# Issuing the stores of projected rows ahead of the load of weights on the sync engine's queue

## The chip, the cores and the metric

The kernel runs on one core of one Trainium2 chip. The metric is device time of one execution in microseconds (us); lower is better. All data are 32-bit floats; the matrix products are made of three passes over high and low parts of both operands.

## The reference

One step of a one-layer hybrid decoder over 1024 prompt tokens and 8 x 4 sample tokens, D = 1024. Cut to what the change touches:

```python
h = rmsnorm(x, g_mix)
proj = h @ w_in                       # q|k|v (1536), z (512), b, a (8 + 8), glu (1024)
qkv = silu(causal_depthwise_conv(concat([qkv_buf, qkv_in]), w_short))   # width 4
o, s_new = gated_delta_rule(l2norm(q), l2norm(k), v, g, beta, s0)       # chunks, a state per head
o = rmsnorm(o, g_o) * silu(z)
cv = silu(group_norm(causal_depthwise_conv(glu(...), w_dw) + b_dw))     # width 31
x = x + concat([o, cv]) @ w_out
```

Then a squared-ReLU MLP of width 4096, a gated per-layer embedding and a last norm. It also returns the recurrent states and the last rows that both convolutions need.

## The kernel before

Features lie on the 128 partitions, tokens along the free axis. The tokens are cut in two segments: s = 0 (512 prompt tokens) and s = 1 (512 prompt tokens and the 32 sample tokens). The work of TensorE (PE) is a list of jobs, JOBS (`plan`): a job is one block of 128 output columns of one projection, with 24 matmuls (8 blocks of the contraction, three passes: L1439). The order is: job 0 the logits ("ab") of s = 0, jobs 1 to 12 its q|k|v blocks, 13 to 20 its GLU blocks, 21 to 24 its z blocks; then job 25 the logits of s = 1, 26 to 29 its z blocks, 30 to 41 its q|k|v blocks, 42 to 49 its GLU blocks; then the output projection and the MLP. Each job has two slots h = 2j and 2j + 1 ("half jobs"). The table SIDE (`schedule`) gives each slot a list of side stages, and every engine's program walks the same slots in order and issues its own part of each stage. The engines meet by semaphores only.

The sync engine (SP) issues nearly all DMAs, in program order; an instruction of it that waits holds all that stand behind it. In an odd slot it calls `load_w` (L775) for the job three after the one that is running: 512 KB of weights into one of three buffers w_raw, after a wait until that running job's last matmul is done, since its weights lay in the same buffer. ScalarE (ACT) then makes w_hi (L1041, `split_hi`), VectorE (DVE) makes w_lo (L1791, `split_lo`).

A q|k|v block goes: PE to PSUM (two banks in turn); ACT copies it out twice (L1069 to raw, L1070 scaled to yb, which frees the PSUM bank); DVE adds the other three taps of the short convolution (L1873, L1874) into yb; ACT applies silu in place (L1204); SP stores yb to a DRAM buffer (`spill_qkv`, L780, 256 or 272 KB), waiting for that silu. A z block is copied out by ACT with silu (L1089) and stored by `spill_z`, which waits until ACT has emptied its PSUM banks. There are three buffers yb; `spill_plan` deals the blocks to them, so ACT's L1069 or L1089 of a later block waits until an earlier store from the same buffer has landed: blocks 0 and 2 of q|k|v share buffer 0, z block 3 of s = 1 and q|k|v block 1 share buffer 1, later blocks are three apart.

The stage that stores block j of q|k|v stands in slot 5 after the block's first, that is the second half of job j + 2; the store of a z block stands in the second half of the next job. All of these are odd slots, and in each of them SP issues the load first and the stages after it.

Other SP stages that the prediction speaks of: `load_qt` (L805) reads a tile of stored q|k|v rows back, after all twelve blocks have landed; `load_pairs` (L829, L832) reads the small matrices Lp that DVE inverts column by column (L2072, L2073); `store_inverses` (L836) and `load_inverses` (L846) bring the inverse back as block diagonals; `load_zt` (L815) reads z rows; `load_rows` (L857) reads x. DVE also runs the wide convolution (taps, L2155 and L2158), the values and states of the recurrence (L2085, L2092), each in its place in the slots.

Of the kernel before, what the change touches and what calls it, by code (L numbers as in the profile page):

```python
# [386 lines left out]
SIDE = schedule()  # L387
# [73 lines left out]
def build(nc, a, o):  # L461
    ctx = ExitStack()
    with ctx:
# [14 lines left out]
        def at(region, name, shape, dt=F32, off=None):  # L478

            if off is None:  # L480
                off = cur.get(region, 0)
            size = int(np.prod(shape[1:])) * 4
            size = (size + 31) // 32 * 32
            cur[region] = off + size
            t = nc.alloc_sbuf_tensor_at(name, shape, dt, offset=region + off)
            assert region + off + size <= ends[region], (name, region + off + size - ends[region])
            return t
# [79 lines left out]
        qt = [at(MX, f"qt{n}", [P, QT, P], off=6144 * n) for n in range(2)]  # L567
        WT = at(MX, "WT", [P, 2, PR, P], off=0)
        zt = [at(MX, f"zt{n}", [P, PR, P]) for n in range(2)]
# [192 lines left out]
        def _(sp):  # L762
            def load_w(job):
                dst = w_raw[job.slot][:, 0:job.kts, 0:job.m]
                i = job.i
                src = {"ab": lambda: w_in[:, O_B:O_B + 2 * H], "qkv": lambda: w_in[:, i * P:(i + 1) * P],
                       "gb": lambda: w_in[:, O_GB + i * P:O_GB + (i + 1) * P], "ga": lambda: w_in[:, O_GA + i * P:O_GA + (i + 1) * P],
                       "z": lambda: w_in[:, O_Z + i * P:O_Z + (i + 1) * P], "out": lambda: w_out[:, i * P:(i + 1) * P],
                       "up": lambda: w_up[:, i * P:(i + 1) * P],
                       "down": lambda: w_down[job.first * P:(job.first + job.kts) * P, i * P:(i + 1) * P],  # L770
                       "gate": lambda: w_gate[:, i * P:(i + 1) * P], "ple": lambda: w_ple[:, i * P:(i + 1) * P]}[job.kind]()
                if job.j >= 3:
                    before = JOBS[job.j - 3]
                    wait(sp, own_mm if before.own else mm, before.u + before.n)
                sp.dma_start(dst, src.rearrange("(k p) c -> p k c", p=P)).then_inc(ld_w[job.slot], 16)  # L775
# [90 lines left out]
            def store_states():  # L866
                sp.wait_ge(sp_up, PR)
                for par in range(2):
                    for q in range(PR):
                        sp.dma_start(o["ssm_s"][0, :, 2 * q + par].rearrange("b d e -> d b e"),  # L870
                                     S0[par * HD:(par + 1) * HD, q, :, :]).then_inc(st_s, 16)
# [30 lines left out]
            def store_y(i):  # L902
# [1 line left out]
                sp.wait_ge(y_cp, e + 1)  # L904
                sp.dma_start(rows_of(o["y_p"][0], o["y_s"], i), yrow[e % 2][0:tokens_of(i)[0], :]).then_inc(st_y[e % 2], 16)

            stages = {"spq": spill_qkv, "spz": spill_z, "qt": load_qt, "zt": load_zt, "pr": store_pairs, "bl": store_rates, "lp": load_pairs,
                      "tt": store_inverses, "tl": load_inverses, "xr": load_rows, "s0": load_states, "ss": store_state,
                      "hq": store_qkv_history, "hg": store_glu_history, "pl": load_p, "y": store_y}

# [31 lines left out]
                sp.dma_start(xin[0:tokens_of(i)[0], i, :], rows_of(a["x_prompt"][0], a["x_sample"], i)).then_inc(ld_x[i], 16)  # L942
            sp.dma_start(o["conf_s"][0, :, 0:HIST - DS, :], a["state_conf_conv"][0, :, DS:HIST, :]).then_inc(st_c, 16)
            for h in range(SLOTS):
                if h % 2 and h // 2 + 3 < len(JOBS):
                    load_w(JOBS[h // 2 + 3])
                for stage in SIDE[h]:
                    if stage == ("sp", 10):
                        store_states()
                    elif stage[0] in stages:  # L950
                        stages[stage[0]](*stage[1:])
# [434 lines left out]
        def _(pe):  # L1386
# [27 lines left out]
            def multiply(job, c, half=None):  # L1414

                s, m = job.s, job.m
                rhs = {"out": op, "up": hh, "gate": hh, "ple": pp}.get(job.kind, hm)[s]
                weights = (w_hi[job.slot], w_lo[job.slot])
                dst, lo, hi = out_of(job, c)
                u = job.u + c  # L1420
                todo = products(job)
                size = len(todo)
                first, end = {None: (0, size), 0: (0, size // 2), 1: (size // 2, size)}[half]
                remainder = min(n for n, (_, w, _) in enumerate(todo) if w)
                if first == 0:
                    pe.wait_ge(w_hid, job.j + 1)
                    if job.own and job.i == 0:
                        pe.wait_ge(y_cp, HT)
                        pe.wait_ge(s_up, NT * CPT + 1)
                    wait(pe, (own_free if job.own else pf)[u % 2], u // 2)  # L1430
                for n in range(first, end):
                    i, w, x = todo[n]
                    if n == max(first, remainder):
                        pe.wait_ge(w_lod, job.j + 1)
                    if not w:
                        ready(job, c, i, x)
                    k = ORDER[i] if job.kind == "out" else i
                    rows = u_rows(s, x, job.first + k) if job.kind == "down" else op_rows(s, x, k) if job.kind == "out" else rhs[x][:, k, :]
                    last = nc.tensor.matmul(dst, weights[w][:, k, 0:m], rows[:, lo:hi], start=n == 0, stop=n == size - 1)  # L1439
                if end == size:  # L1440
                    last.then_inc(own_mm if job.own else mm, 1)
# [343 lines left out]
        def _(dve):  # L1785
# [405 lines left out]
            def norm_scale(s, p):  # L2191
                rows, _, root = norm_rows(s, p)
                dve.wait_ge(cv_r, CONV[(s, p)] + 1)
                nc.vector.tensor_tensor(rows, rows, root, ALU.mult).then_inc(cv_n, 1)
# [81 lines left out]
```

## Time and profile before

| what | value |
|---|---|
| median of 3 runs | 1499.19 us (1499.17 to 1499.4) |
| profiled execution, its own time | 1501.27 us |
| its span in the trace | 1499.5 us |
| PE busy | 1429.9 us, 95% |
| DVE busy | 986.6 us, 66% |
| ACT busy | 629.4 us, 42% |
| granted TensorE clock, mean | 0.989 |
| DMA moved | 153.46 MB, mean 102 GB/s |

Shares are means over the whole span, and the part that the change touches, the mixers of both segments, lies between about 30 and 370 us of it. The profile is one execution; times of the trace count from its span's start. A timeline row gives start, duration, engine, source line, operation, output and inputs, how many were merged, and in square brackets how long the engine had been idle and what ended that. In the chain of work that ended last, a row is start, duration and what it was; "DMA" there is from the issue of a transfer to its landing.

### The profile page before, as it was taken

The numbers are of one execution on the slowest core, as the hardware profiler recorded it, in microseconds if no ns is written. First come the engines' busy times: TensorE is split into PE (matmuls) and PEld (weight loads), VectorE is DVE, ScalarE is ACT, GpSimd is POOL, SyncE is SP. The second block draws the span as 40 slices with busy tenths as digits, with TensorE's granted clock in tenths as the row PEclk, the third lists the DMA queues.
The fourth block names the chain that finished last, engine by engine and source line by source line (L and its number), as shares of the span: only waits on it lengthen the run. The fifth ranks groups of instructions, "written<-read, shape, count | busy, mean of one in ns | idle before, by whom it ended". The sixth has DMA issues, their size and how long they took to land.

```text
span 1499.5 us, 27977 instructions
## 1 busy us (share of the span) xinstructions
PE 1429.9 (95%) x11722; PEld 1256.9 (84%) x11722; DVE 986.6 (66%) x1713; ACT 629.4 (42%) x1031; POOL 68.8 (5%) x84
## 2 busy tenths in 40 slices
PE   5999977999999999999999998999999999999997
PEld 4887777888887777777777776899999999999997
DVE  5866998799665888888976656665434434344553
ACT  5655433645455223352223345555413324234454
POOL 0000100000000050110001000000000000000000
PEclk9999998999999999999999999999999999999999
DMA  7345434233225226333333223433333233233222
GB/s 233 106 141 148 121 117 133 84 99 94 62 88 117 74 63 168 105 88 106 93 97 83 75 59 111 132 110 118 90 94 85 85 93 92 85 86 100 88 85 85
DMA packets 282514, 153.46 MB, mean 102 GB/s; under 512 B 37428, under 2 KB 273132, under 8 KB 282381
## 3 DMA queue, kind: packets, MB, share of 16 engines
q1 hardware_dynamic: 282245, 151.15, 36.0%
q8 instruction: 93, 1.52, 0.4%
q10 hardware_dynamic: 144, 0.52, 0.1%
q14 instruction: 32, 0.26, 0.1%
HBM read 135.06 MB, written 17.00 MB: 101 GB/s over the span
## 4 chain that ended last, share of the span: by engine, by line
PE 76%; DVE 11%; DMA 5%; ACT 3%; issue 3%; SPq 2%; ACTq 0%; DVEq 0%
PE ps L1439 68%; DVE of L2158 3%; DVE yb L1874 1%; DVE w_lo L1791 1%; PE ps L1584 1%; DVE Xp L2073 1%; PE ps L1526 1%; PE ps L1612 1%; DVE prod L2072 1%; DMA qkv_dram<-yb 1%; DMA Lp<-lt_dram 1%; DMA w_raw<-in_w_up 1%; DMA xin<-in_x_prompt 1%; DMA zs_dram<-yb 1%; PE ps L1712 0%
## 5 line engine op out<-in xcount | busy, mean ns | idle before, releaser
L1041 ACT ACTIVATE w_hi<-w_raw 128x1024 fp32r<-128x1024 f32 (+3 forms) x258 | 232.1, 901 | 245.3 <-DMA w_raw<-in_w_down 131.5
L1791 DVE TENSOR_TENSOR w_lo<-w_raw,w_hi 128x1024 fp32r<-128x1024 f32 (+3 forms) x258 | 266.7, 1034 | 63.4 <-ACT w_hi L1041 63.0
L1439 PE MATMUL ps<-hh_hi,w_hi 128*128 128x256 f32 (+1 forms) x960 | 175.5, 324 | 3.4 <-ACT hh_hi L1131 1.9
L2158 DVE SCALAR_TENSOR_TENSOR of<-gl,wdw,of 128x512 f32<-128x512 f32 x240 | 177.5, 779 | 1.0
L1439 PE MATMUL ps<-hh_lo,w_hi 128*128 128x256 f32 (+1 forms) x960 | 178.1, 324 | 0.0
L1439 PE MATMUL ps<-hh_hi,w_lo 128*128 128x256 f32 (+1 forms) x960 | 173.8, 322 | 0.0
L1829 DVE TENSOR_TENSOR xT<-xT,ps 128x512 f32<-128x512 f32 (+2 forms) x152 | 84.0, 553 | 125.1 <-PE ps L1439 124.7
L1439 PEld LDWEIGHTS ps<-hh_hi,w_hi 128*128 128x128 f32 x960 | 143.8, 188 | 19.3 <-issue 2.7
L1439 PE MATMUL ps<-u_hi,w_hi 128*128 128x512 f32 (+2 forms) x768 | 149.9, 330 | 8.6 <-DVE xT L1829 4.7
L1439 PEld LDWEIGHTS ps<-hh_hi,w_lo 128*128 128x128 f32 x960 | 144.9, 188 | 14.0 <-issue 1.0
L1439 PEld LDWEIGHTS ps<-hh_lo,w_hi 128*128 128x128 f32 x960 | 143.7, 188 | 15.0 <-issue 2.4
L1439 PE MATMUL ps<-u_lo,w_hi 128*128 128x512 f32 (+2 forms) x768 | 144.9, 323 | 0.0
L1439 PE MATMUL ps<-u_hi,w_lo 128*128 128x512 f32 (+2 forms) x768 | 143.4, 322 | 0.0
L1118 ACT ACTIVATE u_hi<-yb 128x256 fp32r<-128x256 f32 (+1 forms) x96 | 47.8, 498 | 213.4 <-DVE yb L1820 213.4
L1439 PEld LDWEIGHTS ps<-u_hi,w_hi 128*128 128x128 f32 x768 | 113.5, 188 | 24.7 <-issue 12.1
L1439 PE MATMUL ps<-hm_hi,w_hi 128*128 128x512 f32 (+5 forms) x600 | 119.4, 343 | 14.7 <-ACT yb L1070 9.9
L1439 PEld LDWEIGHTS ps<-u_lo,w_hi 128*128 128x128 f32 x768 | 116.1, 188 | 10.6
L1439 PEld LDWEIGHTS ps<-u_hi,w_lo 128*128 128x128 f32 x768 | 116.0, 188 | 10.6
L1439 PE MATMUL ps<-hm_hi,w_lo 128*128 128x512 f32 (+5 forms) x600 | 110.4, 326 | 8.4 <-DVE w_lo L1791 8.4
L1439 PEld LDWEIGHTS ps<-hm_hi,w_hi 128*128 128x128 f32 (+1 forms) x600 | 92.6, 193 | 30.3 <-issue 16.9
L1439 PE MATMUL ps<-hm_lo,w_hi 128*128 128x512 f32 (+5 forms) x600 | 114.5, 333 | 0.0
L1820 DVE SCALAR_TENSOR_TENSOR yb<-ps,rs 128x256 f32<-128x256 f32 (+1 forms) x96 | 50.2, 522 | 85.8 <-PE ps L1439 83.1
(270 smaller groups left out, 1722.0 us busy)
## 6 DMA issues: line engine op xcount, KB each, us to landing
w_raw<-in_w_up SPq DMA_DIRECT2D x64, 512.0 KB, 4.1
w_raw<-in_w_in SPq DMA_DIRECT2D x48, 512.0 KB, 4.3
w_raw<-in_w_down SPq DMA_DIRECT2D x64, 256.0 KB, 2.8
w_raw<-in_w_down SPq DMA_DIRECT2D x32, 512.0 KB, 3.8
w_raw<-in_w_out SPq DMA_DIRECT2D x16, 512.0 KB, 3.8
w_raw<-in_w_ple_gate SPq DMA_DIRECT2D x16, 512.0 KB, 3.8
qt<-qkv_dram SPq DMA_DIRECT2D x8, 768.0 KB, 6.1
xin<-in_x_prompt SPq DMA_DIRECT2D x8, 512.0 KB, 6.6
```

Source lines behind the costliest of these rows:

```text
L1041: nc.scalar.activation(w_hi[job.slot][:, 0:job.kts, 0:job.m], w_raw[job.slot][:, 0:job.kts, 0:job.m], ACT.Copy).then_inc(w_hid, 1)
L1118: nc.scalar.activation(u_rows(s, 0, i)[:, lo:hi], yb[i % 2][:, lo:hi], ACT.Square).then_inc(u_hi, 1)
L1439: last = nc.tensor.matmul(dst, weights[w][:, k, 0:m], rows[:, lo:hi], start=n == 0, stop=n == size - 1)
L1526: last = nc.tensor.transpose(ps[0:w, 2 + g, k * P:(k + 1) * P], qt[n % 2][:, 4 * g + k, 0:w], ident[:, :])
L1584: return nc.tensor.matmul(ps[to, bank + par, q * HD:(q + 1) * HD], src[rows, q, r], S[rows, q, :], start=(first or q == 0), stop=first, sk ...
L1612: last = nc.tensor.matmul(ps[par * HD:(par + 1) * HD, 2, q * HD:(q + 1) * HD], Kd[r, t % HT, h * HD:(h + 1) * HD], Vn[r, h * HD:(h + 1) * ...
L1791: nc.vector.tensor_tensor(w_lo[job.slot][:, 0:job.kts, 0:job.m], w_raw[job.slot][:, 0:job.kts, 0:job.m], w_hi[job.slot][:, 0:job.kts, 0:jo ...
L1820: nc.vector.scalar_tensor_tensor(out=yb[i % 2][:, lo:hi], in0=src, scalar=0.0, in1=rs[:, lo:hi], op0=ALU.max, op1=ALU.mult).then_inc(freed ...
L1829: nc.vector.tensor_tensor(rows, rows, src, ALU.add).then_inc(freed(job, c), 1)
L1874: ins = nc.vector.scalar_tensor_tensor(out=y[:, 0:HALF], in0=x[:, k:k + HALF], scalar=w(k), in1=y[:, 0:HALF], op0=ALU.mult, op1=ALU.add)
L2072: step(nc.vector.tensor_tensor(pr, bc(Xm[:, 0:c + 1, c], 2, n), bc(Lm[:, c, c + 1:C], 1, c + 1), ALU.mult))
L2158: ins = nc.vector.scalar_tensor_tensor(out=rows, in0=gl[:, p, k:k + HALF], scalar=w, in1=rows, op0=ALU.mult, op1=ALU.add)
```

## The change

In each slot SP first issues the slot's stores of projected rows (stages "spq" and "spz"), then the load of weights, then the slot's other stages in their order. Nothing else is changed, on no other engine. 24 stores of q|k|v blocks and 8 of z blocks move ahead of the load of their slot.

```diff
-            stages = {"spq": spill_qkv, "spz": spill_z, "qt": load_qt, "zt": load_zt, "pr": store_pairs, "bl": store_rates, "lp": load_pairs,
+            spills_first = {"spq": spill_qkv, "spz": spill_z}
+            stages = {"qt": load_qt, "zt": load_zt, "pr": store_pairs, "bl": store_rates, "lp": load_pairs,
...
             for h in range(SLOTS):
+                for stage in SIDE[h]:
+                    if stage[0] in spills_first:
+                        spills_first[stage[0]](*stage[1:])
                 if h % 2 and h // 2 + 3 < len(JOBS):
                     load_w(JOBS[h // 2 + 3])
                 for stage in SIDE[h]:
```

The order on SP's queue at the end of the q|k|v blocks of s = 0, where the first tile is read back; the number behind a buffer's name tells the three buffers apart. The rows of before:

```order
57 L780 DMA qkv_dram<-yb_98 128x512
58 L775 DMA w_raw_85<-in_w_in 128x8x128
59 L775 DMA w_raw_86<-in_w_in 128x8x128
60 L780 DMA qkv_dram<-yb_97 128x512
61 L805 DMA qt_149<-qkv_dram 128x12x128
62 L775 DMA w_raw_84<-in_w_in 128x8x128
```

and of the change:

```order
57 L780 DMA qkv_dram<-yb_98 128x512
58 L775 DMA w_raw_85<-in_w_in 128x8x128
59 L780 DMA qkv_dram<-yb_97 128x512
60 L775 DMA w_raw_86<-in_w_in 128x8x128
61 L805 DMA qt_149<-qkv_dram 128x12x128
62 L775 DMA w_raw_84<-in_w_in 128x8x128
```

The last store (row 60, then 59) and the load change places; the reading back (row 61) stays behind both.

The order on SP's queue where the matrices Lp are read, among the z blocks of s = 0, as a piece of the difference:

```order
-L775 DMA w_raw_84<-in_w_in 128x8x128
-L780 DMA zs_dram<-yb_97 128x512
+L775 DMA w_raw_84<-in_w_in 128x8x128
 L829 DMA rates<-rate_dram 128x32
 L832 DMA Lp<-lt_dram 128x1024
```

The third z store, which stood between the load and the reads of rates and Lp, now stands ahead of the load.

The order on SP's queue around the first q|k|v blocks of s = 1. The rows of the change:

```order
98 L815 DMA zt_152<-zs_dram 128x4x128
99 L857 DMA xT_112<-in_x_by_feature 128x512
100 L780 DMA zs_dram<-yb_98 128x544
101 L775 DMA w_raw_84<-in_w_in 128x8x128
102 L857 DMA xT_112<-in_x_by_feature 128x512
103 L775 DMA w_raw_85<-in_w_in 128x8x128
104 L846 DMA Tbd<-tt_dram 32x8x32 x4
105 L857 DMA xT_112<-in_x_by_feature 128x512
106 L780 DMA qkv_dram<-yb_97 128x544
107 L775 DMA w_raw_86<-in_w_in 128x8x128
108 L815 DMA zt_153<-zs_dram 128x4x128
```

Before, rows 100 and 101 and rows 106 and 107 stood the other way round, and the rest as here: the store of z block 3 was behind the load of job 33, and the store of q|k|v block 0 behind that of job 35.

## Rows read from the trace of the kernel before

**Rows 1.** The page: the chain of work that ended last, by engine.

```profile
PE 76%; DVE 11%; DMA 5%; ACT 3%; issue 3%; SPq 2%; ACTq 0%; DVEq 0%
```

**Rows 2.** A stage: length, busy us of PE, PEld, DVE, ACT, POOL; clock, DMA share, GB/s.

```profile
237.00:262.00 25.00, 17.26 (x206) 15.26 (x206) 21.76 (x43) 7.16 (x13) 0.99 (x1) 0.89 0.55 154
```

**Rows 3.** Timeline of ACT, SP and PE, 43 to 62 us.

```profile
43.91 0.63 ACT L1204 ACTIVATE yb<-yb 128x512 f32<-128x512 f32 x1
45.48 0.58 SPq L780 DMA_DIRECT2D qkv_dram<-yb  x1
50.57 0.60 ACT L1069 ACTIVATE raw<-ps 128x512 f32<-128x512 f32 x1 [2.65 <-issue]
59.17 1.09 PE L1470 MATMUL ps<-c_ident,xs 128*128 128x128 f32 x8 [0.69 <-DVE xs L1949]
```

**Rows 4.** ACT's timeline, the chain, and PE's waits, 100 to 130 us.

```profile
110.35 0.63 ACT L1204 ACTIVATE yb<-yb 128x512 f32<-128x512 f32 x1
...
113.02 4.57 DMA qkv_dram<-yb
117.61 5.04 DMA qt<-qkv_dram
...
PE ps L1526 <- DMA qt<-qkv_dram: 1.3, 1, 1.3
```

**Rows 5.** The chain and DVE around the first Lp; the chain's row for the second Lp.

```profile
184.96 6.17 DMA Lp<-lt_dram
...
191.15 1.23 DVE L2068 TENSOR_TENSOR Lp<-Lp,rates 128x1024 f32<-128x1024 f32 x1 [1.22 <-DMA Lp<-lt_dram]
...
675.65 4.50 DMA Lp<-lt_dram
```

**Rows 6.** SP, the chain, ACT and DVE around z block 3 of s = 1.

```profile
237.10 0.43 SPq L775 DMA_DIRECT2D w_raw<-in_w_in  x1
...
237.63 7.59 DMA zs_dram<-yb
...
245.37 0.38 ACT L1069 ACTIVATE raw<-ps 128x256 f32<-128x256 f32 x1 [6.10 <-DMA zs_dram<-yb]
...
251.54 0.68 DVE L2085 TENSOR_TENSOR Vn<-Vb,ps 32x512 f32<-32x512 f32 x1 [0.57 <-PE ps L1584]
```

**Rows 7.** ACT, the chain, PE and DVE around q|k|v block 0 of s = 1.

```profile
250.08 0.66 ACT L1204 ACTIVATE yb<-yb 128x544 f32<-128x544 f32 x1
...
256.12 4.56 DMA qkv_dram<-yb
...
260.76 0.38 ACT L1069 ACTIVATE raw<-ps 128x256 f32<-128x256 f32 x1 [10.02 <-DMA qkv_dram<-yb]
261.65 2.04 PE L1439 MATMUL ps<-hm_hi,w_hi 128*128 128x256 f32 x8 [4.82 <-ACT yb L1070]
...
264.07 1.04 ACT L1041 ACTIVATE w_hi<-w_raw 128x1024 fp32r<-128x1024 f32 x1
...
265.15 1.23 DVE L1791 TENSOR_TENSOR w_lo<-w_raw,w_hi 128x1024 fp32r<-128x1024 f32 x1 [5.51 <-ACT w_hi L1041]
...
267.73 0.68 DVE L2085 TENSOR_TENSOR Vn<-Vb,ps 32x512 f32<-32x512 f32 x1 [1.36 <-PE ps L1584]
```

**Rows 8.** Two short stages, columns as in rows 2: before and behind PE's 4.82 us stall.

```profile
251.90:257.00 5.10, 4.93 (x58) 4.30 (x56) 4.96 (x14) 0.00 (x0) 0.00 (x0) 1.00 0.03 7
261.60:267.10 5.50, 5.45 (x28) 5.26 (x32) 1.23 (x1) 5.44 (x7) 0.00 (x0) 0.51 0.01 3
```

**Rows 9.** SP's waits, SP's store behind job 7's load, its conversion, a load's landing.

```profile
SPq L780 <- ACT yb L1204: 3.5, 2, 3.1
...
55.64 0.34 SPq L780 DMA_DIRECT2D qkv_dram<-yb  x1
...
61.22 1.05 ACT L1041 ACTIVATE w_hi<-w_raw 128x1024 fp32r<-128x1024 f32 x1
...
w_raw<-in_w_in SPq DMA_DIRECT2D x48, 512.0 KB, 4.3
```

## Prediction

> **What bounds the kernel now.** I read the chain of work that ended last first [rows 1]: it is mostly PE, but DMA holds 5% of it, and in its order of time stores of projected rows stand in it at four places between 45 and 261 us. A store can only be on the chain through who waits for it: ACT, which may not refill a buffer yb before the store from it has landed, or SP, which may not read rows back. So the second view was the timeline of SP, ACT, PE and DVE at these places, and the third the busy time of the stage with the longest stalls: from 237 to 262 us PE is busy 17.26 of 25.00 us, ACT 7.16, and DVE 21.76 [rows 2]. DVE is nearly full there. In DVE's timeline of 206 to 365 us I then looked for idle time alone, since what DVE does not lose it cannot gain.
>
> **The change part by part.** It adds and removes no instruction. It moves 32 stores of SP ahead of the load of their slot; the loads become one store later in the queue. A store that stood behind its load went out only when the running job's last matmul had released that load; now it goes as soon as its own data are ready, unless SP is held by something earlier. For most of the 32 nobody waits, and they are costed at nothing: buffers are taken again three jobs later. Five places count.
>
> *A, block 0 of s = 0.* Its silu ends at 43.91 + 0.63 = 44.54, its store is issued at 45.48, and ACT's copy of block 2 starts at 50.57 after 2.65 us of idling [rows 3]. The store can go 0.9 us earlier. The chain runs from that copy through ACT's work behind it to the scaled rows for which PE stops 0.69 us [rows 3]. 0.9 covers it: A = 0.69. From below it is 0, if ACT is then held by something else.
>
> *B, the first tile read back.* The last silu ends at 110.35 + 0.63 = 110.98; the store goes at 113.02 and lands 4.57 later, then qt is read in 5.04, and PE waits 1.3 for it [rows 4]. Now the store goes 2.0 earlier, so does qt, with the load just ahead of it instead of 5 us ahead. All of PE's 1.3 goes; what PE does ahead of that is next. Should qt be slowed as the first Lp was against the second, 6.17 against 4.50 [rows 5], 1.7 of the 2.0 is lost again. B = 1.3, from below 0.3.
>
> *C, the first Lp.* DVE waits 1.22 us for it [rows 5]. A z store, 0.58 of issue (as in [rows 3]) and 256 KB, stood between the load and Lp, and moves out to before the load. The issue alone brings 0.6. Lp took 6.17 with these bytes just ahead and 4.50 in the second segment [rows 5], so I take the whole wait: C = 1.22, from below 0.6. The Trainium skill's page "DMA: Bandwidth & Descriptors" (section "Queues, rings and completion order") says that descriptors are taken in ring order, but that a later transfer may finish before an earlier one, so bytes ahead need not cost their time: by it only the 0.6 of issue is certain and the sum below would be 9.8. The 4.50 row speaks for the whole wait, and I stay with it.
>
> *D, z block 3 of s = 1.* Load at 237.10, store at 237.63, landing 7.59 later, and ACT has idled 6.10 for it [rows 6]. SP was held there by the transfers of the inverse, ahead of both, so the store goes only 0.53 earlier. More is possible, as 512 KB leave from ahead of it; I count 0.53. DVE's wait of 0.57 behind it [rows 6] shrinks by that: D = 0.53.
>
> *E, block 0 of s = 1.* This is the large one. Its silu ends at 250.08 + 0.66 = 250.74, the store is issued at 256.12, since the load of job 35 waited for PE, and it lands 4.56 later; ACT has idled 10.02, PE then 4.82, and DVE 5.51 for the w_hi that ACT makes behind that copy [rows 7]. In the changed order nothing holds SP between: its last transfers ahead of it are out by then. With D's 0.53 the silu ends at 250.2, the store goes at 250.3, that is 5.82 earlier, and with it ACT's copy and the w_hi, which ends at 265.11 - 5.82 = 259.3. DVE would be there at 265.15 - 5.51 - 0.53 = 259.1, so it waits about 0.2 instead of 5.51. D and E together are 5.82.
>
> *F, DVE's next wait.* Right behind, DVE waits 1.36 for PE [rows 7]. PE started these products at 261.65 after its stall and DVE's Vn began 6.08 later. In that stretch the granted clock was 0.51, that is the lower level of 1.2 GHz, while it was 1.00 (2.4 GHz) just before the stall [rows 8]. With the stall about gone PE starts at 255.8; at the full clock its 5.45 us [rows 8] become about 2.8 (an estimate from the two clocks), and Vn's input is there at 259.2; DVE comes at 259.3 + 1.23 = 260.6 [rows 7]. F = 1.36. If the lower clock stayed, the input would come at 261.9 and F would be 0, the sum 9.0. The Trainium skill's page "TensorE: Matmul & The Clock Gate" (section "Part 1: The HAM clock gate") says that the throttled state is the default and activity releases it, so that a PE that no longer stands still should keep 2.4 GHz; by that rule the sum stays.
>
> *The loads.* Each waits for the running job's end as before. Of 32 stores only two found their silu not yet done when their load had gone, 3.5 us in all [rows 9]; the worst is 3.1, and job 7's load, now behind that store [rows 9], goes at about 56.0, over 3 us later than it did. It lands 4.3 later [rows 9] at 60.3, and ACT converts it at 61.22 [rows 9]. So 0.9 us of cover is left, and the price is 0; without cover, ACT would be late by what lies beyond it.
>
> *Sum.* 0.69 + 1.3 + 1.22 + 5.82 + 1.36 = 10.4 us. In the chain PE and, from the first Lp on, DVE carry each gain on, and what follows hangs on them alone: no time in the program is fixed. The profiled execution took 1501.27 by itself (span 1499.5 and 1.8 around it), so it would be 1490.9; the median of runs stands 2.1 below it, 1499.19 - 10.4 = **1488.8**. From below: A 0, B 0.3, C 0.6, and for D to F, if the store lands as late as D's did (7.59 instead of 4.56), 5.82 - 3.03 = 2.8 and no F: 3.7, that is 1495.5. From above: if D's landing were also 4.56 instead of 7.59, D and E meet their cap of 6.08, and if PE rather than DVE ended that stage, its 4.82, the 2.7 of slow clock and 3.6 of D would come in place of D to F: 11.1 and 3.2 of A to C, 14.3, or 1484.9. I do not believe in the last, as DVE is so full, and cut at 1486.5.
>
> **The rivals.**
> - *Half of it.* E's store leaves early but lands late, or PE stays at 1.2 GHz: gains of 3.7 to 9.0, 1490.2 to 1495.5. For it: D's 7.59 shows how late a store can land. Against: at 250 us the inverse's transfers are done and the load of job 35 is not yet issued.
> - *The change doesn't do what it says.* SP stands at another wait when the data are ready, as it did at D, and each store gains only its load's issue: 0.5 at A and B each, 0.6 at C, 0.53 at E: 2.2, or 1497.0. Against: at E no instruction that waits long stands between.
> - *Slower: loads held behind stores.* SP's new order makes a load wait for ACT's silu, which it never did. Where that is later than the job's end by more than the load's cover, PE gets its weights late. The place is the 24 stores of q|k|v blocks; it decides from 0.9 us of excess on (job 7). Were 8 loads held by 3.1 each with only 0.9 of cover, 8 x 2.2 = 17.6 would be lost against 10.4: 7.2 slower, 1506.4. Against: two late stores in 32 [rows 9], and the larger was held by a wait of ACT that A shortens.
>
> **How the numbers follow.** A measurement of this kernel can tell about 0.2%, 3 us, from no change. Forecast (gains of 9.0 to 12.7, both clocks' F at its end) 0.67, half of it 0.19, no change 0.09, slower 0.05. The first two are faster by over 0.2%: 0.86. The range takes both in, 1486.5 to 1495.5, and leaves out 2 in 10 with the tails.
>
> **What would show it.** In SP's timeline: the store of block 0 of s = 1 some 5 us before, not 0.4 after, the load of job 35. In DVE's: the waits of 5.51 and 1.36 gone or under 0.3 each, and no new one of that size up to 365 us. In PE's: the waits for qt, for the scaled rows and 4.82 gone, and a granted clock near 1.00 in that stretch. The first Lp waited for under 0.3. In ACT's: no wait for weights of over 1 us at job 7. Wrong would be: DVE idle again at the same w_lo (E fell), or a new stall of PE on w_lo behind a held load.

## The result and the profile after

| what | before | changed |
|---|---|---|
| median of the runs | 1499.18 us (4 runs, 1496.41 to 1499.4) | 1490.03 us (4 runs, 1488.93 to 1491.52) |
| profiled execution, its own time; its span | 1501.27; 1499.5 us | 1488.93; 1487.1 us |
| granted TensorE clock, mean | 0.989 | 0.993 |

The ratio is 0.9943, with a 95% interval of 0.9931 to 0.9955: faster by 0.45 to 0.69%, 9.2 us by the medians, where 1488.8 us, 10.4 us less, was forecast. In code lines of the changed kernel everything behind the edit stands 4 further down (L1443 for L1439, L1795 for L1791).

The chain by engine, of the changed kernel, answers to [rows 1]:

```profile
PE 74%; DVE 17%; issue 3%; DMA 2%; ACT 2%; SPq 1%; DVEq 0%; ACTq 0%
```

DMA went from 5% to 2%, and none of the stores is in this chain any more. DVE went from 11% to 17%: it now carries the mixers nearly alone.

Two rows of the view by stage, columns as in [rows 2]: from the issue of z block 3's store or load to DVE's w_lo that waited 5.51 us [rows 7]. First before:

```profile
237.10:265.15 28.05, 20.41 (x220) 18.41 (x221) 21.66 (x44) 10.26 (x17) 0.99 (x1) 0.85 0.49 138
```

and changed:

```profile
233.66:255.53 21.87, 19.88 (x267) 17.66 (x268) 21.53 (x43) 12.97 (x20) 0.99 (x1) 1.00 0.61 177
```

The same piece of work is 6.18 us shorter, with DVE's busy time the same (21.66, 21.53): DVE is now busy 98% of it, and nothing more can be had there. The clock is 1.00 instead of 0.85.

SP and ACT in that stage, changed kernel, the timeline [rows 6, 7]:

```profile
233.66 0.38 SPq L780 DMA_DIRECT2D zs_dram<-yb  x1
234.09 0.43 SPq L775 DMA_DIRECT2D w_raw<-in_w_in  x1
...
245.74 0.34 SPq L780 DMA_DIRECT2D qkv_dram<-yb  x1
248.18 0.38 SPq L775 DMA_DIRECT2D w_raw<-in_w_in  x1
...
237.25 0.39 ACT L1073 ACTIVATE raw<-ps 128x256 f32<-128x256 f32 x1 [1.49 <-DMA zs_dram<-yb]
245.05 0.66 ACT L1208 ACTIVATE yb<-yb 128x544 f32<-128x544 f32 x1 [0.60 <-DVE yb L1878]
247.90 0.38 ACT L1073 ACTIVATE raw<-ps 128x256 f32<-128x256 f32 x1 [2.19 <-DMA qkv_dram<-yb]
```

The store of q|k|v block 0 goes out 0.03 us behind its silu and 2.44 ahead of its load. ACT copies 2.16 us after the store's issue, where it was 4.64 before (260.76 - 256.12), and 3.59 us after that of z block 3 instead of 7.74 (245.37 - 237.63). That the stores would land sooner, and not only leave sooner, was not in the forecast's sum. ACT's waits of 6.10 and 10.02 are 1.49 and 2.19.

DVE at the same w_lo, changed kernel, the timeline:

```profile
253.85 1.76 DVE L2162 SCALAR_TENSOR_TENSOR of<-gl,wdw,of 128x512 f32<-128x512 f32 x2
255.53 1.21 DVE L1795 TENSOR_TENSOR w_lo<-w_raw,w_hi 128x1024 fp32r<-128x1024 f32 x1
256.78 0.68 DVE L2089 TENSOR_TENSOR Vn<-Vb,ps 32x512 f32<-32x512 f32 x1
```

No row has a bracket: 5.51 and 1.36 are gone. So are the waits of A, B and C. The rows that answer to [rows 3, 4, 5], of SP, ACT, PE and DVE:

```profile
44.71 0.34 SPq L780 DMA_DIRECT2D qkv_dram<-yb  x1
...
47.95 0.59 ACT L1073 ACTIVATE raw<-ps 128x512 f32<-128x512 f32 x1
...
58.45 1.03 PE L1474 MATMUL ps<-c_ident,xs 128*128 128x128 f32 x8
...
112.39 0.44 SPq L805 DMA_DIRECT2D qt<-qkv_dram  x1
...
120.54 1.53 PE L1530 MATMUL ps<-c_ident,qt 128*128 128x128 f32 x12
...
176.71 1.06 SPq L780 DMA_DIRECT2D zs_dram<-yb  x1
182.34 0.36 SPq L832 DMA_DIRECT2D Lp<-lt_dram  x1
...
187.69 1.22 DVE L2072 TENSOR_TENSOR Lp<-Lp,rates 128x1024 f32<-128x1024 f32 x1
```

SP's waits answer to [rows 9]:

```profile
SPq L775 <- PE ps L1443: 1097.3, 245, 11.2
SPq L780 <- ACT yb L1208: 79.5, 22, 7.4
```

SP now waits 22 times for a silu instead of twice; the loads behind wait that much less for PE.

To see where the time went, one instruction is followed through both traces: DVE makes 258 w_lo in the same order, so the start of the n-th before, less the start of the n-th in another kernel, is what that kernel has gained by then. The places are named by the start in the kernel before, each behind the term in question; **the mark** is 415.39 us, behind the mixers. All kernels of the experiments stand here too (us gained):

| kernel | 49.68 | 85.89 (A) | 182.48 (B) | 249.75 (C) | 265.15 (D, E) | 276.64 (F) | mark | 526.94 | 613.09 | 1402.9 |
|---|---|---|---|---|---|---|---|---|---|---|
| changed | -0.14 | 0.77 | 2.15 | 3.49 | 9.62 | 10.96 | 10.99 | 11.04 | 10.00 | 11.82 |
| e5, the same again | -0.34 | 0.57 | 1.95 | 3.30 | 9.43 | 10.77 | 10.82 | 9.96 | 6.62 | 6.05 |
| e1, five stores | -0.44 | 0.47 | 1.86 | 2.99 | 9.11 | 10.46 | 10.50 | 9.47 | 5.49 | 4.87 |
| e2, E's store | -0.05 | -0.57 | -0.68 | -0.46 | 5.67 | 7.01 | 7.04 | 6.91 | 6.58 | 6.46 |
| e3, all but E's | -0.50 | 0.41 | 1.79 | 3.14 | 5.60 | 5.53 | 5.58 | 5.51 | 4.75 | 6.15 |
| e4, order only | -0.71 | 0.19 | 1.57 | 2.13 | 8.26 | 9.60 | 9.64 | 9.56 | 6.34 | 7.80 |
| e6, loads last | -0.46 | 0.45 | 1.83 | 3.17 | 9.31 | 10.64 | 10.67 | 10.60 | 7.95 | 12.27 |
| e7, store on ACT | -0.29 | -0.07 | 0.23 | 0.58 | 5.27 | 5.28 | 5.32 | 5.33 | 5.39 | 5.26 |
| e8, loads held | -0.36 | -4.34 | -2.13 | -0.78 | 5.35 | 6.69 | 6.74 | 6.60 | 2.73 | 2.72 |

The steps of the first row are A 0.91, B 1.38, C 1.34, D and E 6.13, F 1.34: 11.1 us, all before 280 us. What lies behind the mark moves by up to 6 us between two executions of the same kernel (rows one and two). The experiments are therefore read at the mark, and the tail by itself.

Two things limit this reading. The kernel before was traced once, and every gain is measured against that one execution. Its stretches ahead of the mark scatter too: in e2 and e7 nothing at A, B and C was changed, and yet from 49.68 to 249.75 they lost 0.41 and gained 0.87 us, and z block 3's store, also untouched there, landed up to 2 us sooner than in the trace of the kernel before (rows at e7). And by the medians each kernel gained less than at the mark: changed 9.2, e1 5.5, e2 4.8, e3 3.1, e4 6.5, e5 9.0, e6 10.0, e7 1.2 and e8 2.4 us. So the mark shows the order and the rough size of the terms; it may overstate D and E by some 2 us, which one trace can't settle.

### The profile page after: what moved, and what is told of

Same layout as the page of the kernel before. It is cut to its first block, busy times and chain, and to the rows that moved or that the text cites. A ratio compares the mean times of both kernels' runs of the same rounds, so it can differ in the third digit from the quotient of the medians.

```text
span 1487.1 us, 27977 instructions
## 1 busy us (share of the span) xinstructions
PE 1424.4 (96%) x11722; PEld 1251.6 (84%) x11722; DVE 985.8 (66%) x1713; ACT 629.3 (42%) x1031; POOL 68.8 (5%) x84
## 4 chain that ended last, share of the span: by engine, by line
PE 74%; DVE 17%; issue 3%; DMA 2%; ACT 2%; SPq 1%; DVEq 0%; ACTq 0%
PE ps L1443 67%; DVE of L2162 5%; DVE w_lo L1795 2%; DVE yb L1878 2%; DVE Xp L2077 1%; PE ps L1588 1%; DVE prod L2076 1%; PE ps L1616 1%; PE ps L1530 1%; DMA w_raw<-in_w_up 1%; DMA xin<-in_x_prompt 1%; DVE Vn L2089 0%; DVE xT L1833 0%; PE ps L1628 0%; PE ps L1710 0%
## 5 line engine op out<-in xcount | busy, mean ns | idle before, releaser
L1795 DVE TENSOR_TENSOR w_lo<-w_raw,w_hi 128x1024 fp32r<-128x1024 f32 (+3 forms) x258 | 267.1, 1035 | 55.0 <-ACT w_hi L1045 54.5
L1443 PE MATMUL ps<-hh_hi,w_hi 128*128 128x256 f32 (+1 forms) x960 | 176.4, 326 | 3.3 <-ACT hh_hi L1135 1.9
L1443 PE MATMUL ps<-hh_lo,w_hi 128*128 128x256 f32 (+1 forms) x960 | 179.0, 326 | 0.0
L1443 PE MATMUL ps<-hh_hi,w_lo 128*128 128x256 f32 (+1 forms) x960 | 173.8, 323 | 0.0
L1443 PEld LDWEIGHTS ps<-hh_hi,w_hi 128*128 128x128 f32 x960 | 144.2, 188 | 19.4 <-issue 2.7
L1443 PEld LDWEIGHTS ps<-hh_lo,w_hi 128*128 128x128 f32 x960 | 144.4, 188 | 15.2 <-issue 2.4
L1443 PE MATMUL ps<-u_hi,w_hi 128*128 128x512 f32 (+2 forms) x768 | 149.2, 329 | 8.2 <-DVE xT L1833 4.8
L1443 PEld LDWEIGHTS ps<-hh_hi,w_lo 128*128 128x128 f32 x960 | 144.9, 188 | 14.1 <-issue 1.0
L1443 PE MATMUL ps<-u_lo,w_hi 128*128 128x512 f32 (+2 forms) x768 | 144.2, 322 | 0.0
L1443 PE MATMUL ps<-u_hi,w_lo 128*128 128x512 f32 (+2 forms) x768 | 143.4, 322 | 0.0
L1443 PEld LDWEIGHTS ps<-u_hi,w_hi 128*128 128x128 f32 x768 | 113.2, 188 | 24.1 <-issue 12.3
L1443 PE MATMUL ps<-hm_hi,w_hi 128*128 128x512 f32 (+5 forms) x600 | 117.8, 340 | 8.0 <-ACT yb L1085 3.5
L1443 PEld LDWEIGHTS ps<-u_hi,w_lo 128*128 128x128 f32 x768 | 115.9, 188 | 10.5
L1443 PEld LDWEIGHTS ps<-u_lo,w_hi 128*128 128x128 f32 x768 | 115.6, 188 | 10.4
L1443 PE MATMUL ps<-hm_hi,w_lo 128*128 128x512 f32 (+5 forms) x600 | 109.2, 324 | 7.4 <-DVE w_lo L1795 7.4
L1443 PE MATMUL ps<-hm_lo,w_hi 128*128 128x512 f32 (+5 forms) x600 | 111.5, 327 | 0.0
L1443 PEld LDWEIGHTS ps<-hm_hi,w_hi 128*128 128x128 f32 (+1 forms) x600 | 91.3, 190 | 23.4 <-issue 9.5
```

What stands on the lines that cost most here:

```text
L1795: nc.vector.tensor_tensor(w_lo[job.slot][:, 0:job.kts, 0:job.m], w_raw[job.slot][:, 0:job.kts, 0:job.m], w_hi[job.slot][:, 0:job.kts, 0:jo ...
```

## The experiments

The first four ran on one chip together, and so did the last four; beside each set ran the kernel before (medians 1500.2 and 1499.27 us). The edits of e1 to e4, e6 and e7 are made in the kernel before. The whole times of e1 to e4 came out 1.5 to 3.2 us above the values expected for the theories, although three of the marks came within 0.2 us of the theories' values and e3's stood above its own; the kernel before beside them stood 1.0 us higher than in the first measurement, and the rest is open.

**e1: five stores only.** Of the 32 stores only those of A to E go ahead of their load.

```diff
+                first = [x for x in SIDE[h] if x in (("spq", 0, 0), ("spq", 0, QT - 1), ("spz", 0, 2), ("spz", 1, 3), ("spq", 1, 0))]
+                for stage in first:
+                    stages[stage[0]](*stage[1:])
                 if h % 2 and h // 2 + 3 < len(JOBS):
...
-                    elif stage[0] in stages:
+                    elif stage[0] in stages and stage not in first:
```

> Only five of the 32 stores go ahead of their slot's load: q|k|v blocks 0 and 11 of s = 0, z block 2 of s = 0, z block 3 and q|k|v block 0 of s = 1. Theory (a store counts only where somebody waits for its landing, and somebody waits at these five): the mixers get as much shorter as in the changed kernel, 11.0 us at VectorE's w_lo of about 415 us, within 0.3, and the time is that of the changed kernel, 1489 to 1491.5. Rival (moving all 32 takes stores out of the way of loads, or the other 27 are waited for somewhere too): 1 us or more is missing at that mark.

Measured: 10.50 at the mark; time 1494.72 us, ratio 0.9954 (0.9939 to 0.9968). That is 0.2 us below the theory's band and 0.5 above the rival's. Up to the mark five stores bring all but 0.3 to 0.5 us of what 32 bring, so there the other 27 were rightly costed at nothing. The time was expected at 1489 to 1491.5 us; the traced execution lost 5.6 us behind the mark, nearly as much as the changed kernel itself did in e5 (4.8), so that this loss doesn't speak for the 27 stores.

**e2: E's store only.** The list `first` holds block 0 of s = 1 and nothing else.

```diff
+                first = [x for x in SIDE[h] if x == ("spq", 1, 0)]
```

> Only the store of q|k|v block 0 of s = 1 goes ahead of its load. Theory (VectorE is full around it, and its waits of 5.51 and 1.36 us both hang on this store): 6.9 us at the mark of 415 us, its wait of 0.57 stays; 1492.3. If the gain needed the earlier z store too (PE's first stall and its lower clock stay): 5.5 or less, 1493.7.

Measured: 7.04 at the mark, as expected; 1495.41 us, ratio 0.9962 (0.9947 to 0.9977).

**e3: all but E's store.** The list holds all 32 stores but that one.

```diff
+                first = [x for x in SIDE[h] if x[0] in ("spq", "spz") and x != ("spq", 1, 0)]
```

> All stores go ahead but that of q|k|v block 0 of s = 1. Theory (the terms add up, each at its own place): first store 0.8, read back 1.3, Lp 1.3, z store 0.57, 4.0 us in all at the mark; 1495.2. Rival (the z store alone frees PE, so that the job ends earlier, the load and so the store behind it too): 6 us or more, since the store then goes up to 2.4 us earlier without having been moved.

Measured: 5.58 at the mark, between the two values expected; 1497.08 us, ratio 0.9975 (0.9965 to 0.9985). D is the reason. By step, E alone is worth 5.67 + 0.46 = 6.13 and D alone 5.60 - 3.14 = 2.46; both together are worth 6.13 and not 8.6. D alone was counted at 0.53, the earlier issue; the rest is its landing. D's gain is taken out of the same idle time of DVE that E empties. Without E's store moved, DVE (e3, timeline) still waits for the same two things as in [rows 7], only less for the first:

```profile
259.55 1.23 DVE L1794 TENSOR_TENSOR w_lo<-w_raw,w_hi 128x1024 fp32r<-128x1024 f32 x1 [3.59 <-ACT w_hi L1044]
262.21 0.68 DVE L2088 TENSOR_TENSOR Vn<-Vb,ps 32x512 f32<-32x512 f32 x1 [1.44 <-PE ps L1587]
```

**e4: the order without the earliness.** All 32 stores ahead of their load, but held until the very matmul for which the load waits, so that both go out at the time of the load.

```diff
+                first = [x for x in SIDE[h] if x[0] in ("spq", "spz")]
+                if first:
+                    running = JOBS[h // 2]
+                    wait(sp, mm, running.u + running.n)
+                for stage in first:
+                    stages[stage[0]](*stage[1:])
```

> The order on the queue is that of the changed kernel, but each of the 32 stores first waits, as its load does, for the running job's last matmul: the store is not earlier than before but by the load's own issue, 0.4 us, and only stands ahead of the load's bytes. Theory A (half of the gain is the landing, which took 4.6 to 7.6 us behind a load and 2.2 to 3.6 ahead of it): first store 0.8, read back 1.3, Lp 0 (the same bytes stand ahead of it), z store 0.57, q|k|v block 0 of s = 1 3 to 5.5, next wait 1.36: 7 to 9.5 at the mark, 1489.7 to 1492.2. Theory B (the gain is the earlier issue, the landing hardly depends on the order): 0.4 us at each place, 2 us at the mark, 1497.

Measured: 9.64 at the mark; 1493.68 us, ratio 0.9957 (0.9942 to 0.9972). SP and ACT at E in e4, where the store stands ahead of the load (timeline):

```profile
249.56 0.34 SPq L780 DMA_DIRECT2D qkv_dram<-yb  x1
249.94 0.43 SPq L775 DMA_DIRECT2D w_raw<-in_w_in  x1
...
251.89 0.38 ACT L1075 ACTIVATE raw<-ps 128x256 f32<-128x256 f32 x1 [4.82 <-DMA qkv_dram<-yb]
```

and in e3, where it stands behind it:

```profile
250.09 0.40 SPq L775 DMA_DIRECT2D w_raw<-in_w_in  x1
250.53 0.58 SPq L780 DMA_DIRECT2D qkv_dram<-yb  x1
...
255.15 0.39 ACT L1072 ACTIVATE raw<-ps 128x256 f32<-128x256 f32 x1 [8.13 <-issue]
```

The load goes out at nearly the same time in both, 249.94 and 250.09; the store goes 0.97 us earlier, and ACT copies 3.26 earlier: 2.33 us from issue instead of 4.62. So 2.29 us of the store's landing is the 512 KB that leave just ahead of it. In both the load goes some 5.6 us earlier than in the kernel before, where it stood just ahead of the store at 256.12 [rows 7]:

```profile
255.68 0.40 SPq L775 DMA_DIRECT2D w_raw<-in_w_in  x1
```

The job for whose end it waits began behind the copy that z block 3's landing held [rows 6], and that landing is short now. So order alone gets 9.64 of 10.99 at the mark (6.5 of 9.2 us by the medians), far above what it would be if the time of issue were what counts, and a little above the band of the other theory. It falls short at C (0.56 instead of 1.34), where the z store's bytes still leave just ahead of Lp: DVE waits 0.71 there.

**e5: the changed kernel again.** No edit.

> The changed kernel itself once more, beside the others on one chip. The theory so far: all of the change's gain lies before the logits' end of the second mixer; at the VectorE w_lo that starts at 415.39 us in the kernel before it stands 11.0 +-0.3 us earlier, and DVE's waits between 206 and 286 us are gone again. What comes and goes behind 415 us is the granted clock: short stretches at half clock (some 3.4 us long, 1.7 us lost each) that fall or do not fall at the same products. So if the whole time differs from the first execution's gain by over 1 us, the number of such stretches behind 415 us must differ with it, by 1 for every 1.4 to 1.7 us. Rival: the tail differs by some other wait of DVE or POOL in the sample stage, with the clock at 1.00 there.

Measured: 10.82 at the mark, as expected; 1490.27 us (1488.72 to 1494.83, 6 runs), ratio 0.9947 (0.9934 to 0.9961). The profiled execution took 1494.83, 5.9 us more than the first. The view by stage shows where. Around and behind the mark, at the same pieces of work, which come some 10 us later in the kernel before, three times: the kernel before,

```profile
529.00:539.00 10.00, 10.00 (x135) 8.67 (x134) 5.88 (x6) 2.39 (x3) 6.95 (x5) 1.00 0.21 56
676.00:690.00 14.00, 11.13 (x41) 8.39 (x40) 10.37 (x25) 3.12 (x5) 0.00 (x0) 0.88 0.38 110
```

the changed kernel,

```profile
518.00:528.00 10.00, 10.00 (x128) 8.37 (x125) 4.29 (x5) 2.39 (x3) 6.40 (x5) 0.83 0.20 56
666.00:680.00 14.00, 11.00 (x47) 8.42 (x47) 10.77 (x25) 3.75 (x6) 0.00 (x0) 1.00 0.38 109
```

and the same again:

```profile
398.00:410.00 12.00, 8.47 (x50) 8.27 (x49) 8.67 (x15) 5.81 (x9) 0.00 (x0) 0.72 0.16 45
518.00:528.00 10.00, 10.00 (x142) 8.64 (x142) 3.32 (x4) 2.27 (x3) 5.10 (x4) 0.66 0.20 54
672.00:684.00 12.00, 9.62 (x36) 7.43 (x35) 9.25 (x23) 1.26 (x2) 0.00 (x0) 0.86 0.28 92
```

A clock of 0.83 in 10 us is a loss of 1.7 us of TensorE time, 0.66 of 3.4, 0.88 in 14 again of 1.7: one stretch of some 3.4 us at half clock, two, and one. With the 128 products of 64x8 (L1670; they start at 528 us in the kernel before, at 517 and 518 in the two others) the kernel before had none, the changed one lost one and e5 two; around 680 they had one, none and one. Five such stretches between 398 and 1400 us in e5 (8.5 us) stand against two in the changed kernel (3.4): 5.1 us apart. By the table the two differ by 0.17 us at the mark and by 5.77 at 1402.9, and the steps between lie where the stretches lie. The expectation holds for this pair; the rival, a wait with the clock at 1.00, has at most the remaining 0.5 us. It does not hold for every kernel: e6 gains 4.3 us between 613.09 and 1402.9, and the one stretch that it lacks there is worth 1.7. Two of the three places are near 400 and 680 us, where PE had stood still; the one near 520 us is spoken of at the end.

**e6: the loads last.** In each slot the load goes behind all stages.

```diff
             for h in range(SLOTS):
-                if h % 2 and h // 2 + 3 < len(JOBS):
-                    load_w(JOBS[h // 2 + 3])
                 for stage in SIDE[h]:
...
+                if h % 2 and h // 2 + 3 < len(JOBS):
+                    load_w(JOBS[h // 2 + 3])
```

> In each odd slot the load of weights goes behind all other stages of its slot, not only behind the stores; so loads are also held behind the reading back, the store of the inverse (8.5 us of waiting in the kernel before) and the reads of its blocks. If the loads have the cover that the changed kernel's trace shows (a converted weight lies some 5 us before its job starts), the mark at 415.39 us stands 11.0 +-0.6 us earlier, as in the changed kernel, and no wait of ACT for weights over 6 us turns into a wait of PE. If the prediction's slower rival holds (cover of 0.9 us, each held load paying the rest), the load held behind the inverse alone costs 7 us and the mark gains 4 or less.

Measured: 10.67 at the mark; 1489.29 us, ratio 0.9939 (0.9922 to 0.9957), not to be told from the changed kernel. The load held longest is that behind the inverse's store (e6, SP's timeline):

```profile
228.35 0.33 SPq L836 DMA_DIRECT2D tt_dram<-Xp  x1
228.72 0.43 SPq L775 DMA_DIRECT2D w_raw<-in_w_in  x1
```

That load went out at 221.97 in the kernel before, so with the 3.2 us gained by then it is some 10 us late, and at most 0.3 us is lost at the mark. ACT waited 2.00 us for these weights (its w_hi at 233.63), and that wait did not reach PE.

**e7: E's store on another queue.** In the kernel before, ACT issues that one store, held like the load of job 35.

```diff
+                if (s, j, c) == (1, 2, 0):
+                    m, _ = spilled("qkv", 1, 0)
+                    running = JOBS[job.j]
+                    act.wait_ge(mm, running.u + running.n)
+                    act.wait_ge(silu_done, QT + 1)
+                    act.dma_start(qkv_dram[0:P, HALF:HALF + TS[1]], yb[m][:, 0:TS[1]]).then_inc(st_yb[m], 16)
```

> The kernel before, with one store changed: that of q|k|v block 0 of s = 1 is issued on ScalarE's own queue, held until the same matmul as the load of job 35, so that store and load go out at the same time from two queues. What is asked: why a store lands 4.6 us after its issue behind a load and 2.3 us ahead of it. If the bytes ahead in the same queue do it, the store lands 2.2 to 2.9 us after its issue and the mark gains 1.7 to 2.4 us. If all queues share the DMA engines alike, so that 512 KB at the same time cost the same from any queue, it lands 4.2 to 4.7 us after its issue and the mark gains between -0.3 and 0.4 us.

Measured: 5.32 at the mark; 1498.04 us, ratio 0.9992 (0.9979 to 1.0005). SP and ACT in e7 (timeline):

```profile
251.60 0.40 SPq L775 DMA_DIRECT2D w_raw<-in_w_in  x1
...
251.65 0.36 ACTq L1071 DMA_DIRECT2D qkv_dram<-yb  x1
255.48 0.39 ACT L1075 ACTIVATE raw<-ps 128x256 f32<-128x256 f32 x1 [6.87 <-DMA qkv_dram<-yb]
```

Side by side from two queues the copy follows 3.83 us after the store's issue: between 2.2 ahead of the load and 4.6 behind it, and in neither of the expected bands. So 1.5 of the 2.3 us stay when the load is on another queue. That speaks for a price that is mostly shared behind the queues and only in part a matter of being second in one; it is a single execution, and the split stays open. The mark says nothing here: it gained 5.3, but z block 3's store happened to land 2.0 us sooner than in the kernel before (5.77 instead of 7.74, nothing there was changed), and the chain behind it moved: the load of job 35 went 4.08 us earlier than in the kernel before. In e2, where that store is untouched too, it took 6.28. The rows of e7, then of e2:

```profile
237.04 0.53 SPq L780 DMA_DIRECT2D zs_dram<-yb  x1
242.81 0.39 ACT L1075 ACTIVATE raw<-ps 128x256 f32<-128x256 f32 x1 [4.22 <-DMA zs_dram<-yb]
...
238.09 0.53 SPq L780 DMA_DIRECT2D zs_dram<-yb  x1
244.37 0.39 ACT L1072 ACTIVATE raw<-ps 128x256 f32<-128x256 f32 x1 [4.63 <-DMA zs_dram<-yb]
```

Of three executions with this store behind its load, the trace from which D and E were forecast shows the longest landing.

**e8: loads held a job longer.** The changed kernel; the loads of jobs 6 to 12 wait for the job after the one that releases their buffer.

```diff
-                    before = JOBS[job.j - 3]
+                    before = JOBS[job.j - (2 if 6 <= job.j <= 12 else 3)]
```

> The changed kernel, with the loads of jobs 6 to 12 held for one job more: each waits for the end of the job after the one that released its buffer, 5.9 to 6.4 us later. This is the prediction's slower rival made true, seven times over. By the rival as priced there (0.9 us of cover, the excess of 5.0 or more paid each time) it costs 35 us. By the changed kernel's trace (a load lands 4.5 us after its issue, w_hi takes 1.06, and the job that needs it starts two jobs, 11.8 to 12.8 us, after the normal issue) a load held by one job is ready within 0.4 us of its need, so the cost at the mark is 0 to 4 us: the mark at 415.39 us stands 7 to 11 us earlier than in the kernel before.

Measured: 6.74 at the mark, that is 4.1 to 4.3 us lost against the changed kernel, just outside the expected 0 to 4; 1496.87 us, ratio 0.9990 (0.9980 to 1.0001). The way it is lost was not foreseen. PE's idle rows in e8 (timeline):

```profile
66.97 2.07 PE L1443 MATMUL ps<-hm_hi,w_hi 128*128 128x512 f32 x8 [1.15 <-ACT yb L1074]
86.79 2.08 PE L1443 MATMUL ps<-hm_hi,w_hi 128*128 128x512 f32 x8 [1.18 <-ACT yb L1074]
99.36 2.09 PE L1443 MATMUL ps<-hm_hi,w_hi 128*128 128x512 f32 x8 [1.33 <-ACT yb L1074]
```

and ACT's ahead of the second:

```profile
84.52 1.06 ACT L1045 ACTIVATE w_hi<-w_raw 128x1024 fp32r<-128x1024 f32 x1 [4.86 <-DMA w_raw<-in_w_in]
85.48 0.58 ACT L1073 ACTIVATE raw<-ps 128x512 f32<-128x512 f32 x1
85.96 0.68 ACT L1074 ACTIVATE yb<-ps,wsh 128x512 f32<-128x512 f32 x1
```

PE does not wait for weights. It waits for a PSUM bank that ACT would have emptied, had ACT not stood 4.86 us in front of a w_hi whose load was late.

## Why the prediction was right, step by step

- *What bounds the kernel.* Right: the four stores of the chain left it, and DVE is the limit of the stage of D and E, busy 98% of it now (21.53 of 21.87 us).
- *A, 0.69; B, 1.3; C, 1.22.* Measured 0.91, 1.38 and 1.34. All three sit a little under what the runs show, by less than places without an edit move. At B the read went 5.2 us earlier (112.39 instead of 117.61) and not 2.0, more than PE's wait could use. For C two causes were weighed, 0.6 of issue alone or the whole wait because of the bytes just ahead. The runs speak for both together: in the changed kernel the read of Lp was issued 0.5 us earlier than the chain had moved by then (184.96 - 182.34, less 2.15), and the rest of 1.34 is its landing. e4 has the store ahead of the load but still just ahead of Lp, and gains 0.56 with 0.71 of waiting left; with the store out 5.6 us ahead of Lp the wait is gone. The rule of the Trainium skill's page "DMA: Bandwidth & Descriptors" (section "Queues, rings and completion order"), that a later transfer may finish before an earlier one, gives no licence to count bytes ahead at nothing: in this trace 512 KB ahead cost a store 2.3 us.
- *D and E, 5.82.* Measured 6.13, against the cap of 6.08 that the text gave. The mechanism was right and the size too small, in one step: "it lands 4.56 later" was carried over to the new order. The landings were 2.16 and 3.59 instead of 4.64 and 7.74. It cost the forecast only 0.3 us, because DVE has no more idle time to give. Nor do D and E add up: alone they give 2.46 and 6.13. Forecast and measurement lean on the same trace of the kernel before, so their agreement to 0.3 us says little of other executions of it.
- *F, 1.36, on condition of the clock.* Measured 1.34, and the condition can be seen both ways. In the changed kernel and in e1, e2, e5, e6 and e8 PE has no stall of over 1.7 us there, the clock stays up, and F is gained. In e3 and e7 PE stalls 4.81 and 3.63 us, the clock falls to half for some 7 us, and F is not gained. e4 lies between: a stall of 2.08, one short stretch at half clock, and F gained all the same. Two rows of e3 by stage, the second half of the stall and what follows it:

```profile
252.00:254.00 2.00, 0.00 (x0) 0.00 (x0) 1.93 (x5) 0.00 (x0) 0.00 (x0) 1.00 1.01 306
...
256.00:258.00 2.00, 1.95 (x9) 1.98 (x10) 0.00 (x0) 1.96 (x3) 0.00 (x0) 0.50 0.03 8
```

  Here the trace agrees with the Trainium skill's page "TensorE: Matmul & The Clock Gate" (section "Part 1: The HAM clock gate"), by which activity releases the throttled state. The forecast's reading of it, that a PE that doesn't stand still keeps 2.4 GHz, holds at this place and not near 520 us, where the clock fell in the changed kernel with PE busy 10.00 of 10.00 us (rows at e5); there the measurement decides.
- *The loads.* Costed at nothing, and nothing was paid. The cover of 0.9 us for job 7 was too small: in the changed kernel that load went at 53.39, and ACT's w_hi did not wait for it.
- *The slower rival.* Its mechanism exists (e8), its price does not: 7 loads held by 6 us each cost 4.2 us in all, 0.6 each, not "the excess over 0.9"; a load some 10 us late in e6 cost 0.3 us at most. The point from which it decides is not when ACT would like to convert, but when ACT, stuck there, makes PE's PSUM banks late.
- *The other rivals.* "Half of it" fell as the store both left and landed early, and PE kept 2.4 GHz; "doesn't do what it says" as SP stood at nothing else when E's data were ready (its terms add up to 2.1, not 2.2).
- *The whole.* 10.4 forecast; 11.1 in the mixers by the one pair of traces, and 9.2 by the medians. That the two errors, mixers above and whole time below, stay this small is in part luck. "Carry each gain on" held up to the mark; behind it the gain grew by 0.8 us in one execution of the changed kernel and shrank by 4.8 in the other. Where the 1.9 us between 11.1 and 9.2 went isn't shown. One candidate is the late landing at D in the trace of the kernel before. Another is the clock near 520 us: its mean from 518 to 538 us is 0.91 or 0.83 in all six traces in which the stores of A to E all go ahead of their loads (changed, e1, e4, e5, e6, e8) and 1.00 in the four others (the kernel before, e2, e3, e7). So this loss of 1.8 to 3.4 us goes along with the change, by a way that no run here shows, and is hardly mere scatter; the stretch near 680 us comes and goes in both groups. The rows by stage of the changed kernel, then of e2:

```profile
518.00:538.00 20.00, 20.00 (x172) 15.81 (x170) 14.29 (x15) 5.08 (x7) 12.15 (x8) 0.91 0.23 67
...
518.00:538.00 20.00, 20.00 (x209) 16.77 (x206) 13.85 (x13) 6.30 (x9) 11.93 (x8) 1.00 0.29 80
```

## What to carry to other kernels

On one queue, put the transfer that somebody will wait for ahead of the bulk load that nobody needs soon: a 512 KB load just ahead doubled the landing of a 272 KB store (2.3 to 4.6 us), and that counted for more than the time of issue. Gains that fill the same engine's idle time do not add up, so work out first how much idle time the next engine in line has. And where executions of one kernel differ by 6 us, follow one instruction through two traces: two executions of the changed kernel agreed to 0.2 us up to the mark that way, and it shows where the rest begins. But trace the kernel before more than once, since places that no edit had touched moved by up to 0.9 us, and by 2 at one landing.

## What the runs showed of the hardware that was not expected

- The landing of the same store depends on what leaves with it: block 0 of s = 1 took 2.16 to 2.33 us to ACT's copy ahead of a load, 3.83 beside one on another queue, 4.62 to 4.64 behind one. z block 3 took 3.4 to 3.7 ahead and 5.8 to 7.7 behind, and the latter varied by 2 us between executions with nothing changed.
- TensorE's clock fell to half for some 3.4 us, or twice that, at the same few places of the program in execution after execution, but not in each. At two of them PE had stood still: 3.50 us up to 413.88 and 2.47 up to 683.23 in the kernel before; but a stall of 2.61 in the changed kernel, up to 673.38, brought no fall. Near 520 us it fell while PE was busy 10.00 of 10.00 us, around the 128 products of 64x8 (L1670 in the kernel before): in all six traces in which the stores of A to E go first, and in none of the four others, with the same products in the same order. What decides this, and whether one stretch or two are lost, stays open.
